# Writing the second copy of k in the layers' attentions on ScalarE and VectorE instead of by DMA

## The chip, the core and the metric

The kernel runs on one core of a Trainium2 chip. The metric is the device time of one execution in microseconds. Engines: TensorE (PE, its weight loads PEld), VectorE (DVE), ScalarE (ACT), GpSimd (POOL) and SyncE (SP), which issues the DMAs named here.

## The reference, cut to what matters

The program computes three blocks in a row on 512 tokens of width 1024. The change touches the second block, which has two layers, and in each layer two attentions:

```python
for layer in range(2):
    h = rms_norm(x, g_mix[layer]); proj = h @ w_in[layer]
    # qa, ka, va: 8 heads of 64;  qb, kb: 8 heads of 64;  vb: 4 heads of 128
    out_a = dsa_mixer(qa, ka, va, iq, ik, iw)     # softmax over the 128 keys that the indexer picks
    out_b = diff_mixer(qb, kb, vb, lam, ...)      # softmax p0 - lam * softmax p1, then a norm
    x = x + concat(out_a, out_b) @ w_out[layer]
    ...                                           # gated feed-forward
```

In both, logits are q k^T / 8 plus a mask by chunks of 64 tokens, in float32.

## The kernel before, in words

`attend_layer` (line 1741) is one attention over 8 heads ("units"), each with 4 tiles of 128 queries: 32 steps n, with u = n // 4 and t = n % 4. It is called four times, twice per layer: first for `diff_mixer` (called the first attention here, beside `Choose`, whose `late` at line 2929 puts three MAX8 or three MATCH_REPLACE8 on VectorE at every odd step up to 23), then for `dsa_mixer` (the second attention, beside `Difference`, lines 2987 to 3077, which puts smaller pieces on VectorE and ScalarE).

**The split of q and k.** A float32 product is made in parts of reduced precision, hi and lo. TensorE transposes the q or k of one head into a PSUM bank (line 1848, four matmuls, 64 x 512 result). Then ScalarE rounds it to hi (`rounding`, line 1943) and VectorE subtracts to get lo (`rest`, line 1902). q has hi in partitions 0 to 63 and lo in 64 to 127 of one tile. k needs its hi in both halves of `k_hi`, and its lo in both halves of `k_lo`, since a score is two matmuls of 128 rows, q against k_hi (line 1866) and q against k_lo (line 1867). Split j is head j // 2, k if j is even and q if j is odd.

**Who writes the upper halves.** For head 0, line 1942 (ScalarE) and line 1901 (VectorE) write partitions 64 to 127 from PSUM as well. For heads 1 to 7, SyncE copies the lower half to the upper with two DMAs (line 1827), one when hi is there (`rounded`), one when lo is there (`rested`). The copies of odd and even heads count on `copied0` and `copied1`. At t = 0 of a unit TensorE waits for them (line 1859).

**The order.** Splits 0 to 3 run ahead of the steps in banks 5 to 7. Splits 4 to 15 are issued after the odd steps, j = 4 + n // 2 at step n (`split_after`, line 1781), all in bank 5, so split j waits for `rested` of split j - 1 (line 1845). k's splits 4, 6 .. 14 belong to n = 1, 5 .. 21, and VectorE makes their lo after the reduce of step n + 1. At step n TensorE issues the two score matmuls, the transposes of step n - 2 (line 1875), the weighting of step n - 4 (line 1888), then a split. VectorE issues the reduce of step n (line 1923, bias and row maximum), what `beside` has, a `rest`, then maybe a store and `finish` (lines 1908, 1910). ScalarE issues the store of step n - 2 (line 1816), the exponential of step n (line 1955), what `beside` has, then a `rounding`. Each engine goes through its own list in order. The reduce of step n waits for the exponential of step n - 3, and the score of step n for the reduce of step n - 3.

**SyncE's list** is: copies of head 1, then the loads of `beside` (line 2955, or line 3022: 15 small loads in the last attention), copies of heads 2 to 7, and before the copies of head 6 the load of the first weight unit of the next stage (line 698), which waits for the scores of 16 steps.

Of the kernel before, what the change touches and what calls it, by code (L numbers as in the profile page):

```python
# [9 lines left out]
F32 = mybir.dt.float32  # L10
ACT = mybir.ActivationFunctionType
AX_X = mybir.AxisListType.X

P = 128
# [362 lines left out]
DH = 64  # L377
# [1363 lines left out]
def attend_layer(core, scratch_at, ident, pr, q_at, k_at, q_split, k_hi, k_lo, v_of, bias_of, out_of, width, scale, dve_from,  # L1741
                 beside, first=None, shift=0):
# [9 lines left out]
    nc = core.nc  # L1752
# [3 lines left out]
    units = A_HEADS  # L1756
# [8 lines left out]
    def spot(u):  # L1765
        return (u + shift) % units

    def keys(n):
        return P * (n % TT + 1)
# [4 lines left out]
    def split_bank(j):  # L1774
        return core.bank(split_banks[j % 3] if j < early else 5)

    def last_on_bank(j):

        return j - 3 if j < early else early - 1 if j == early else j - 1

    def split_after(n):

        j = early + n // 2
        return j if n % 2 and j < splits else None
# [7 lines left out]
        return bank[0:DH], k_hi[0:DH, u, :], k_lo[0:DH, u, :]  # L1792

    with stage(nc, "split_turned", "rounded", "rested", "scored", "biased", "exp_done", "turned", "stored_act", "stored_dve",
               "weighed", "inverted", "out_done", "doubled_act", "doubled_dve", "copied0", "copied1", *(first.SEMS if first else ()), *beside.SEMS, starts=beside.STARTS) as (
            block, split_turned, rounded, rested, scored, biased, exp_done, turned, stored_act, stored_dve,
            weighed, inverted, out_done, doubled_act, doubled_dve, *own):
        copied, own = own[0:2], own[2:]
        if first:
            first.take(own[0:2])  # L1800
            own = own[2:]
# [15 lines left out]

        @block.sync
        def _(sp):
            for u in range(1, units):  # L1820
                if u >= 3:
                    sp.wait_ge(copied[u % 2], 32 * ((u - 1) // 2))
                if first and u == 6:
                    first.load(sp, scored)
                for ready, k in ((rounded, k_hi), (rested, k_lo)):
                    sp.wait_ge(ready, 2 * u + 1)
                    sp.dma_start(k[DH:P, spot(u), :].bitcast(F32), k[0:DH, spot(u), :].bitcast(F32)).then_inc(copied[u % 2], 16)
                if u == 1:
                    beside.on_sync(sp)
            for half in range(2):  # L1830
                sp.wait_ge(copied[half], 32 * ((units - 1 + half) // 2))
            beside.end_sync(sp)
            if first:
                first.end_sync(sp)
# [5 lines left out]
        @block.tensor  # L1840
        def _(pe):
            def split(j):
                u = j // 2
                if j >= 3:
                    pe.wait_ge(rested, last_on_bank(j) + 1)
                for t in range(TT):
                    at = (k_at, q_at)[j % 2] + DH * u
                    mm = nc.tensor.transpose(split_bank(j)[0:DH, t * P:(t + 1) * P], pr[:, t, at:at + DH], ident)
                mm.then_inc(split_turned, 1)

            for j in range(early):
                split(j)
            for n in range(steps + 4):
                if n < steps:
                    u, t, nk = n // TT, n % TT, keys(n)
                    if t == 0:
                        pe.wait_ge(rested, 2 * u + 2)
                        if u:
                            pe.wait_ge(copied[u % 2], 32 * ((u + 1) // 2))
                        else:  # L1860
                            pe.wait_ge(doubled_act, 1)
                            pe.wait_ge(doubled_dve, 1)
                    if n >= DEPTH:
                        pe.wait_ge(biased, n - DEPTH + 1)
                    q = q_split[:, spot(u), t * P:(t + 1) * P]
                    nc.tensor.matmul(core.bank(n % DEPTH)[:, 0:nk], q, k_hi[:, spot(u), 0:nk], start=True, stop=False)
                    nc.tensor.matmul(core.bank(n % DEPTH)[:, 0:nk], q, k_lo[:, spot(u), 0:nk], start=False, stop=True
                                     ).then_inc(scored, 1)
                if 2 <= n < steps + 2:
                    s = n - 2  # L1870
                    pe.wait_ge(exp_done, s + 1)
                    if s >= 2:
                        stored(pe, s - 2)
                    for k in range(0, keys(s), P):
                        mm = nc.tensor.transpose(core.bank(3 + s % 2)[:, k:k + P], pb[:, s % DEPTH, k:k + P], ident)
                    mm.then_inc(turned, 1)
                if n >= 4:
                    s = n - 4
                    u, t, g = s // TT, s % TT, s // per_bank
                    at = s % per_bank * stride  # L1880
                    stored(pe, s)
                    if s == 0:
                        beside.wait_ones(pe)
                        pe.wait_ge(rested, early)
                    if g >= 2:
                        pe.wait_ge(out_done, g - 1)
                    for c in range(t + 1):
                        mm = nc.tensor.matmul(core.bank(6 + g % 2)[:, at:at + columns],
                                              pt[:, s % DEPTH, c * P:(c + 1) * P], v_of(u, c, columns),
                                              start=(c == 0), stop=(c == t))  # L1890
                    mm.then_inc(weighed, 1)
                if split_after(n):
                    split(split_after(n))

        @block.vector
        def _(dve):
            def rest(j):
                src, hi, lo = parts(j)
                dve.wait_ge(rounded, j + 1)
                if j == 0:  # L1900
                    nc.vector.tensor_tensor(k_lo[DH:P, spot(0), :], src, hi.bitcast(F32), ALU.subtract).then_inc(doubled_dve, 1)
                nc.vector.tensor_tensor(lo, src, hi.bitcast(F32), ALU.subtract).then_inc(rested, 1)

            def finish(g):
                bank = core.bank(6 + g % 2).rearrange("p (t w) -> p t w", t=per_bank)
                f = factors[:, g % 2, 0:per_bank].unsqueeze(2)
                dve.wait_ge(weighed, per_bank * (g + 1))
                nc.vector.reciprocal(f, bank[:, :, width:width + 1]).then_inc(inverted, 1)
                dve.wait_ge(inverted, g + 1)
                nc.vector.tensor_tensor(out_of(g), bank[:, :, 0:width], f.broadcast_to([P, per_bank, width]), ALU.mult  # L1910
                                        ).then_inc(out_done, 1)

            for j in range(early):
                rest(j)
            for n in range(steps + 5):
                if n < steps:
                    u, t, nk = n // TT, n % TT, keys(n)
                    dve.wait_ge(scored, n + 1)
                    if n == 0:
                        beside.wait_bias(dve)  # L1920
                    if n >= DEPTH:
                        dve.wait_ge(exp_done, n - DEPTH + 1)
                    nc.vector.tensor_tensor_reduce(sb[:, n % DEPTH, 0:nk], core.bank(n % DEPTH)[:, 0:nk], bias_of(u, t, nk),
                                                   -scale, -PICKED, ALU.add, ALU.min, stats[:, n % 4, :]
                                                   ).then_inc(biased, 1)
                    beside.on_vector(dve, n)
                    if first:
                        first.on_vector(dve, n)
                if n and split_after(n - 1):
                    rest(split_after(n - 1))  # L1930
                if 2 <= n < steps + 2 and by_dve(n - 2):
                    store(dve, n - 2, nc.vector.tensor_copy).then_inc(stored_dve, 1)
                if n >= 5 and (n - 5) % per_bank == per_bank - 1:
                    finish((n - 5) // per_bank)

        @block.scalar
        def _(act):
            def rounding(j):
                src, hi, lo = parts(j)
                act.wait_ge(split_turned, j + 1)  # L1940
                if j == 0:
                    nc.scalar.activation(k_hi[DH:P, spot(0), :], src, ACT.Copy).then_inc(doubled_act, 1)
                nc.scalar.activation(hi, src, ACT.Copy).then_inc(rounded, 1)

            for j in range(early):
# [2787 lines left out]
```

## Time and profile before

| | us |
|---|---|
| median of 3 runs | 3281.97 (3281.41 to 3283.87) |
| the profiled execution, device time | 3286.44 |
| its span, first to last instruction | 3284.7 |
| PE busy | 3136.2 (95%) |
| DVE busy | 1728.4 (53%) |
| ACT busy | 1269.4 (39%) |
| first split of the four attentions (line 1848) | 882.0, 941.1, 1570.8, 1629.6 |
| mean granted TensorE clock | 0.975 of full speed |

A timeline row has the start in us, the duration in us, engine, line, instruction, destination and sources, shape, how many instructions it stands for, and in brackets how long the engine sat idle before and what ended that. A row of busy time by stretch has the stretch, its length, then for PE, PEld, DVE, ACT and POOL the busy time and the count, then PE's granted clock, the share of the DMA engines and GB/s. Two durations in a row can overlap by some hundredths on an engine that is pipelined, so the price of an instruction is read from its start to the next start.

### The profile page before, as it was taken

What the parts mean: (1) busy time and instruction counts of PE and PEld (TensorE: products, weight loads), DVE (VectorE), ACT (ScalarE), POOL (GpSimd) and SP (SyncE); (2) the same over time, 40 slices, a digit from 0 to 9 for tenths busy, and PEclk for the clock granted to TensorE, in tenths of its full rate; (3) what the DMA queues carried; (4) which work ended last, traced back from release to release, by engine and by line L of the source; (5) the groups of instructions that cost most, each with busy time, mean ns of one, the idle gap of its engine ahead of it and who ended that gap; (6) DMA issues with size and microseconds to landing.
All of it is one profiled execution on the core that took longest, in us unless ns stands there. A gap on an engine that the chain in (4) does not pass through costs nothing. (4 is left out here: it accounts for less than half of the span.)

```text
span 3284.7 us, 40508 instructions
## 1 busy us (share of the span) xinstructions
PE 3136.2 (95%) x15662; PEld 2624.6 (80%) x15662; DVE 1728.4 (53%) x2586; ACT 1269.4 (39%) x1804; POOL 251.8 (8%) x242
## 2 busy tenths in 40 slices
PE   8979999999989999999899999999899999899998
PEld 6768888788777888888678888788777889788887
DVE  3355666446885434368855343485456344453332
ACT  3335433333474222243653222365244555232222
POOL 0011000002200000004000000001000172000000
PEclk9979999999999999999999999899999999999998
DMA  4211232222113232222133322243224301423231
GB/s 152 91 40 40 90 102 92 87 84 95 41 49 102 91 102 90 92 90 65 36 93 94 102 90 99 68 131 101 83 97 148 132 30 52 147 91 102 90 103 51
DMA packets 181823, 290.21 MB, mean 88 GB/s; under 512 B 12029, under 2 KB 112977, under 8 KB 181162
## 3 DMA queue, kind: packets, MB, share of 16 engines
q1 hardware_dynamic: 181673, 288.18, 26.9%
q8 instruction: 98, 1.61, 0.2%
q14 instruction: 52, 0.42, 0.0%
HBM read 269.13 MB, written 10.60 MB: 85 GB/s over the span
## 5 line engine op out<-in xcount | busy, mean ns | idle before, releaser
L445 DVE TENSOR_TENSOR w_lo<-ring,w_hi 128x2048 fp32r<-128x2048 f32 (+2 forms) x220 | 500.9, 2277 | 620.2 <-ACT w_hi L439 620.0
L272 PE MATMUL psum<-h_hi,w_hi 128*128 128x512 f32 x1824 | 717.9, 394 | 2.2 <-SPq L126 1.5
L273 PE MATMUL psum<-h_lo,w_hi 128*128 128x512 f32 x1824 | 710.9, 390 | 0.0
L274 PE MATMUL psum<-h_hi,w_lo 128*128 128x512 f32 x1824 | 710.9, 390 | 0.0
L439 ACT ACTIVATE w_hi<-ring 128x2048 fp32r<-128x2048 f32 (+2 forms) x220 | 415.8, 1890 | 678.5 <-PE psum L274 667.7
L272 PE MATMUL psum<-s_hi,w_hi 128*128 128x512 f32 x1088 | 430.9, 396 | 20.2 <-DVE work L915 7.5
L274 PE MATMUL psum<-s_hi,w_lo 128*128 128x512 f32 x1088 | 428.4, 394 | 0.0
L273 PE MATMUL psum<-s_lo,w_hi 128*128 128x512 f32 x1088 | 426.2, 392 | 0.0
L272 PEld LDWEIGHTS psum<-h_hi,w_hi 128*128 128x128 f32 x1824 | 343.1, 188 | 82.5 <-issue 10.1
L273 PEld LDWEIGHTS psum<-h_lo,w_hi 128*128 128x128 f32 x1824 | 343.1, 188 | 72.6 <-issue 2.4
L274 PEld LDWEIGHTS psum<-h_hi,w_lo 128*128 128x128 f32 x1824 | 343.0, 188 | 72.0
L272 PE MATMUL psum<-w_hi,h_hi 128*128 128x512 f32 (+2 forms) x736 | 288.7, 392 | 3.3 <-DVE h_lo L2637 2.3
L274 PE MATMUL psum<-w_hi,h_lo 128*128 128x512 f32 (+2 forms) x736 | 280.8, 382 | 0.0
L273 PE MATMUL psum<-w_lo,h_hi 128*128 128x512 f32 (+2 forms) x736 | 280.5, 381 | 0.0
L533 DVE TENSOR_TENSOR s_lo<-work,s_hi 128x1024 fp32r<-128x1024 f32 x64 | 78.3, 1224 | 343.7 <-ACT s_hi L527 343.6
L272 PEld LDWEIGHTS psum<-s_hi,w_hi 128*128 128x128 f32 x1088 | 206.0, 189 | 65.6 <-DVE work L915 8.0
L274 PEld LDWEIGHTS psum<-s_hi,w_lo 128*128 128x128 f32 x1088 | 205.6, 189 | 46.8
L273 PEld LDWEIGHTS psum<-s_lo,w_hi 128*128 128x128 f32 x1088 | 206.0, 189 | 45.4
L527 ACT ACTIVATE s_hi<-work 128x1024 fp32r<-128x1024 f32 (+1 forms) x64 | 67.7, 1059 | 419.2 <-PE psum L274 406.9
L272 PEld LDWEIGHTS psum<-w_hi,h_hi 128*128 128x128 f32 x736 | 140.8, 191 | 30.2 <-issue 5.0
L273 PEld LDWEIGHTS psum<-w_lo,h_hi 128*128 128x128 f32 x736 | 140.8, 191 | 25.8 <-issue 2.4
L274 PEld LDWEIGHTS psum<-w_hi,h_lo 128*128 128x128 f32 x736 | 140.4, 191 | 26.3
(472 smaller groups left out, 3822.6 us busy)
## 6 DMA issues: line engine op xcount, KB each, us to landing
ring<-in_w_in SPq DMA_DIRECT2D x66, 1024.0 KB, 5.0
ring<-in_w_up SPq DMA_DIRECT2D x44, 1024.0 KB, 5.1
ring<-in_w_down SPq DMA_DIRECT2D x33, 1024.0 KB, 4.9
ring<-in_w_gate SPq DMA_DIRECT2D x22, 1024.0 KB, 5.3
ring<-in_w_ffn_in SPq DMA_DIRECT2D x22, 1024.0 KB, 5.0
ring<-in_w_out SPq DMA_DIRECT2D x16, 1024.0 KB, 5.0
ring<-in_w_ffn_down SPq DMA_DIRECT2D x11, 1024.0 KB, 4.8
residual<-sum_rows SPq DMA_DIRECT2D x16, 256.0 KB, 5.7
```

Of the source, the lines that this page charges most:

```text
L272: nc.tensor.matmul(bank, l_hi, r_hi, start=start, stop=False)
L273: nc.tensor.matmul(bank, l_hi, r_lo, start=False, stop=False)
L274: return nc.tensor.matmul(bank, l_lo, r_hi, start=False, stop=stop)
L439: self.core.nc.scalar.activation(hi, self.core.raw(s, a)[:, :, 0:n], ACT.Copy).then_inc(r.rounded[s], 1)
L445: self.core.nc.vector.tensor_tensor(lo, self.core.raw(s, a)[:, :, 0:n], hi.bitcast(F32), ALU.subtract).then_inc(r.split[s], 1)
L527: self.core.nc.scalar.activation(self.core.s_hi[:, s, :, :], self.src[:, bass.ds(4 * c + 2 * half, 2), :], ACT.Copy).then_inc(self.source_ ...
L533: return self.core.nc.vector.tensor_tensor(self.core.s_lo[:, s, :, :], self.src[:, bass.ds(4 * c + 2 * half, 2), :], self.core.s_hi[:, s, ...
```

## The change

The upper halves of k are written from PSUM for every head, and the 28 pairs of DMAs (7 in each of four attentions) are gone, with their two semaphores and waits. TensorE now waits for `doubled_act` and `doubled_dve` at t = 0. SyncE's list is the loads of `beside` and the weight unit.

```diff
         def _(sp):
-            for u in range(1, units):
-                if u >= 3:
-                    sp.wait_ge(copied[u % 2], 32 * ((u - 1) // 2))
-                if first and u == 6:
-                    first.load(sp, scored)
-                for ready, k in ((rounded, k_hi), (rested, k_lo)):
-                    sp.wait_ge(ready, 2 * u + 1)
-                    sp.dma_start(k[DH:P, spot(u), :].bitcast(F32), k[0:DH, spot(u), :].bitcast(F32)).then_inc(copied[u % 2], 16)
-                if u == 1:
-                    beside.on_sync(sp)
-            for half in range(2):
-                sp.wait_ge(copied[half], 32 * ((units - 1 + half) // 2))
+            beside.on_sync(sp)
+            if first:
+                first.load(sp, scored)
             beside.end_sync(sp)
...
                     if t == 0:
                         pe.wait_ge(rested, 2 * u + 2)
-                        if u:
-                            pe.wait_ge(copied[u % 2], 32 * ((u + 1) // 2))
-                        else:
-                            pe.wait_ge(doubled_act, 1)
-                            pe.wait_ge(doubled_dve, 1)
+                        pe.wait_ge(doubled_act, u + 1)
+                        pe.wait_ge(doubled_dve, u + 1)
...
             def rest(j):
                 src, hi, lo = parts(j)
                 dve.wait_ge(rounded, j + 1)
-                if j == 0:
-                    nc.vector.tensor_tensor(k_lo[DH:P, spot(0), :], src, hi.bitcast(F32), ALU.subtract).then_inc(doubled_dve, 1)
+                if j % 2 == 0:
+                    nc.vector.tensor_tensor(k_lo[DH:P, spot(j // 2), :], src, hi.bitcast(F32), ALU.subtract).then_inc(doubled_dve, 1)
                 nc.vector.tensor_tensor(lo, src, hi.bitcast(F32), ALU.subtract).then_inc(rested, 1)
...
             def rounding(j):
                 src, hi, lo = parts(j)
                 act.wait_ge(split_turned, j + 1)
-                if j == 0:
-                    nc.scalar.activation(k_hi[DH:P, spot(0), :], src, ACT.Copy).then_inc(doubled_act, 1)
+                if j % 2 == 0:
+                    nc.scalar.activation(k_hi[DH:P, spot(j // 2), :], src, ACT.Copy).then_inc(doubled_act, 1)
                 nc.scalar.activation(hi, src, ACT.Copy).then_inc(rounded, 1)
```

## Rows read from the trace of the kernel before

**Rows 1.** Who waited for whom, both attentions of layer 0: us, times, longest.

```profile
ACT work L1955 <- DVE work L1923: 24.7, 40, 1.2
...
PEld psum L1848 <- DVE second_k_lo L1902: 7.3, 10, 2.1
```

**Rows 2.** Busy time by stretch: length, PE, PEld, DVE, ACT, POOL, clock, DMA, GB/s.

```profile
900.50:907.00 6.50, 5.84 (x46) 5.08 (x44) 6.43 (x22) 3.93 (x10) 0.00 (x0) 1.00 0.17 42
...
954.00:960.50 6.50, 6.18 (x51) 5.68 (x50) 6.15 (x17) 5.27 (x13) 0.00 (x0) 1.00 0.18 42
```

**Rows 3.** Timeline, layer 0, first attention: start, us, engine, line, instruction.

```profile
904.12 0.68 DVE L1923 CUSTOM_DVE_ANT_0 work<-psum,work 128x512 f32<-128x512 f32 x1
...
908.77 0.58 ACT L1943 ACTIVATE second_k_hi<-psum 64x512 fp32r<-64x512 f32 x1
...
910.10 0.68 DVE L1902 TENSOR_TENSOR second_k_lo<-psum,second_k_hi 64x512 fp32r<-64x512 f32 x1
...
910.70 0.15 DVE L1908 RECIPROCAL work<-psum 128x2 f32<-128x2 f32 x1
...
911.23 0.68 DVE L1923 CUSTOM_DVE_ANT_0 work<-psum,work 128x512 f32<-128x512 f32 x1
...
932.12 0.29 DVE L1923 CUSTOM_DVE_ANT_0 work<-psum,work 128x128 f32<-128x128 f32 x1 [0.59 <-PE psum L1867]
```

**Rows 4.** Timeline, start of the same attention, ScalarE and VectorE.

```profile
883.25 0.59 ACT L1943 ACTIVATE second_k_hi<-psum 64x512 fp32r<-64x512 f32 x1
...
883.74 0.58 ACT L1943 ACTIVATE second_q<-psum 64x512 fp32r<-64x512 f32 x1
...
883.87 0.68 DVE L1901 TENSOR_TENSOR second_k_lo<-psum,second_k_hi 64x512 fp32r<-64x512 f32 x1 [5.72 <-ACT second_k_hi L1943]
...
884.59 0.68 DVE L1902 TENSOR_TENSOR second_k_lo<-psum,second_k_hi 64x512 fp32r<-64x512 f32 x1
```

**Rows 5.** Timeline, layer 0, second attention, ScalarE and VectorE.

```profile
953.78 0.58 ACT L1943 ACTIVATE second_k_hi<-psum 64x512 fp32r<-64x512 f32 x1
...
954.56 0.67 DVE L1902 TENSOR_TENSOR second_k_lo<-psum,second_k_hi 64x512 fp32r<-64x512 f32 x1
...
955.88 0.72 ACT L1955 ACTIVATE work<-work 128x512 f32<-128x512 f32 x1 [0.60 <-DVE work L1923]
...
957.64 0.68 DVE L1902 TENSOR_TENSOR second_q<-psum,second_q 64x512 fp32r<-64x512 f32 x1 [0.28 <-ACT second_q L1943]
...
973.73 0.58 ACT L1943 ACTIVATE second_k_hi<-psum 64x512 fp32r<-64x512 f32 x1
...
974.34 0.68 DVE L1902 TENSOR_TENSOR second_k_lo<-psum,second_k_hi 64x512 fp32r<-64x512 f32 x1 [0.23 <-ACT second_k_hi L1943]
...
979.97 0.57 ACT L1943 ACTIVATE second_k_hi<-psum 64x512 fp32r<-64x512 f32 x1
...
981.20 0.67 DVE L1902 TENSOR_TENSOR second_k_lo<-psum,second_k_hi 64x512 fp32r<-64x512 f32 x1
```

**Rows 6.** The copies of line 1827, their users, and what line 1866 waited for.

```profile
909.42 0.46 SPq L1827 DMA_DIRECT2D second_k_hi<-second_k_hi  x1
...
918.31 0.31 PE L1866 MATMUL psum<-second_k_hi,second_q 128*128 128x128 f32 x1
...
DMA to landing us min/median/max: 2.2/2.2/4.1
...
1641.53 0.59 SPq L1827 DMA_DIRECT2D second_k_lo<-second_k_lo  x1
...
1645.73 0.19 PEld L1866 LDWEIGHTS psum<-second_k_hi,second_q 128*128 128x128 f32 x1 [1.20 <-issue]
...
  issue: 2.2, 2
```

**Rows 7.** Busy time by stretch, columns as in group 2: the clock falls.

```profile
888.00:890.00 2.00, 2.00 (x8) 1.43 (x7) 2.00 (x8) 1.35 (x5) 0.00 (x0) 0.50 0.29 66
...
887.50:894.00 6.50, 5.89 (x35) 4.77 (x36) 6.44 (x22) 5.13 (x12) 0.00 (x0) 0.74 0.29 76
```

More of the change, by code:

```diff
@@ L1794, in attend_layer @@
     with stage(nc, "split_turned", "rounded", "rested", "scored", "biased", "exp_done", "turned", "stored_act", "stored_dve",
-               "weighed", "inverted", "out_done", "doubled_act", "doubled_dve", "copied0", "copied1", *(first.SEMS if first else ()), *beside.SEMS, starts=beside.STARTS) as (
+               "weighed", "inverted", "out_done", "doubled_act", "doubled_dve", *(first.SEMS if first else ()), *beside.SEMS, starts=beside.STARTS) as (
             block, split_turned, rounded, rested, scored, biased, exp_done, turned, stored_act, stored_dve,
             weighed, inverted, out_done, doubled_act, doubled_dve, *own):
-        copied, own = own[0:2], own[2:]
         if first:
```

## The prediction

> **What bounds the kernel now.** The page shows TensorE busy for 95% of the span, but the change touches only the four attentions, some 60 us each of 3285, so I read those stretches alone. First, who waited for whom: in the two attentions of layer 0, ScalarE's exponentials waited 40 times for VectorE's reduce, 24.7 us in all, and TensorE's splits waited ten times for VectorE's lo of k, 7.3 us [rows 1]. The loop of TensorE, VectorE and ScalarE goes round through VectorE. Second, busy time by stretch: in the first attention VectorE is busy 6.43 of 6.50 us and TensorE 5.84; in the second VectorE 6.15, TensorE 6.18, ScalarE 5.27 [rows 2]. So in the first attention VectorE is the bound, and in the second none has much room. Third, the timeline of the first attention: the reduce of a unit's last tile starts at 904.12 and again at 911.23, a period of 7.1 us per head in which VectorE has no idle time that the view names; its first long wait for TensorE after the picking has ended comes at 932.12, 0.59 us [rows 3]. What is put on VectorE there comes out at the end one for one. Last, the DMA rows, for what the copies cost now [rows 6].
>
> **Removed: 56 copies.** There are 28 of k_hi and as many of k_lo. They run beside all engines. The hi copy issued at 909.42 is for head 5 (split 10, step 13), whose first score, step 20, comes at 918.31 [rows 6]: 9 us ahead of need, against a landing of 2.2 us. So for nearly every head the copy is worth nothing on the path. The exception is the last attention, where the copies of head 2 stand behind 15 small loads in SyncE's queue: the lo copy is issued at 1641.53, the longest landing of that attention is 4.1 us, sum 1645.6, and TensorE's first score of that head starts at 1645.73 after 1.20 us in which the weight load waited for nothing that the view names [rows 6]. All of line 1866's idle of that kind is 2.2 us in two entries, and I take the pair (weight load and matmul) to be this one event. I take 1.1 us gained, with 0 and 1.2 as its ends. Of SyncE's list nothing gets later: the loads of `beside` and the weight unit move ahead of the copies, the latter still behind its wait for 16 steps of scores. Two semaphores and SyncE's waits at the end go; their conditions are long met, so I put 0.
>
> The Trainium skill (DMA: Bandwidth & Descriptors, "Rules for kernel authors") advises to issue a DMA early and wait for it late, so that its fixed cost is overlapped. The landing of 2.2 us and the lead of 9 us [rows 6] agree, and by that rule too nothing but the one late head is won.
>
> **Added on VectorE: 28 subtracts of 64x512 from PSUM.** The same instruction pair exists for head 0: the upper-half subtract starts at 883.87, the next at 884.59, so 0.72 us, with a duration of 0.68 [rows 4]. From the lo of k at 910.10 to what follows at 910.70 it is 0.60 [rows 3]. The second of two adjacent ones does not start under the shadow of a short read, so I take 0.71 and keep 0.60 as the low end.
> - First attention, 7 heads: head 1's lies in the splits ahead of the steps, where VectorE runs without a gap and everything later hangs on it; the other six lie at steps 2, 6 .. 22, all in the saturated part. 7 x 0.71 = 5.0 us, low end 7 x 0.60 = 4.2.
> - Second attention: also 5.0 if it all comes through. The path is: lo of k, then the reduce of the next step, then the exponential, which waits 0.60 us for it (955.88), then ScalarE without a gap to the rounding of q, for which VectorE waits 0.28 us (957.64) [rows 5], then TensorE, which waits for that lo. So a later reduce makes the whole turn later. Low end: where TensorE's next split came 0.3 us after lo of k, that much could be swallowed in four of seven heads, 4.2 - 1.2 = 3.0.
>
> **Added on ScalarE: 28 roundings.** Start to start is 0.49 us (883.25, 883.74) [rows 4]. The new one stands ahead of the lower half's, and VectorE waits for the latter before both subtracts, so hi is 0.48 us later. In the first attention it is hidden: rounding ends at 908.77 + 0.57 = 909.34 and the subtract starts at 910.10 [rows 3], 0.76 us of room; were VectorE free earlier, this cover would go. In the second attention the room between the end of rounding and the subtract is, for splits 4, 6 .. 14: 0.40, 0.21, 0.12, 0.04, 0.03 and 0.66 us. The second, fifth and sixth can be read from [rows 5] (953.78 + 0.57 against 954.56; 973.73 + 0.58 against 974.34, which even waited 0.23; 979.97 + 0.57 against 981.20). What exceeds the room is 0.08 + 0.27 + 0.36 + 0.44 + 0.45 + 0 = 1.6 us, as VectorE's start is put off. Part of the 0.45 is swallowed by a TensorE that had 0.3 us in hand there, so I take 1.3; the ends are 0 and 1.6. TensorE's own new waits are met before `rested` of q is, which it waits for anyway.
>
> **The sum.** First attentions 2 x 5.0 = 10.0, second 2 x (5.0 + 1.3) = 12.6, less 1.1: +21.5 us. The profiled execution is 3286.44 us with a span of 3284.7, so 1.7 lies around the span and it would be 3307.9; it is 4.5 above the median of the runs. Against the median 3281.97 the change gives 3303.5 us. With all low ends it is 2 x 4.2 + 2 x 3.0 - 1.2 = +13.2 (3295.2), with all high ends 2 x 5.0 + 2 x 6.6 = +23.2, and with the clock below +30.
>
> **Rivals.**
> (a) The second attention hides its part. Its engines are less full, and a wait that the view puts down to VectorE may have slack behind it. Then only the first attentions pay: 2 x 4.2 to 2 x 5.0, less 1.2, so +7 to +9, near 3290. Against it: the exponential and the split both wait for VectorE in that stretch [rows 5], and TensorE cannot make up what it lost in a ring of waits. Chance 0.14.
> (b) The clock falls once more. At the start of the attention, after TensorE's gaps, the granted clock is 0.50 of full speed from 888 to 890, that is 1.2 instead of 2.4 GHz [rows 7]. Now VectorE's subtracts make these gaps longer. If TensorE dropped inside each attention another time, at the loss of the first fall (6.5 us at a mean of 0.74 [rows 7], so 1.7 us of clock), the four would add 6.8: about 3310. Against it: between the starts the loop keeps TensorE busy 5.84 of 6.50 us [rows 2], 90%, and 0.7 us more on a head of 7.1 leaves 82%. Chance 0.07. The Trainium skill (TensorE: Matmul & The Clock Gate, "HAM oscillation") describes such re-throttling in kernels whose waits come back in every tile; by it the extra waits of each head would be the danger, and the trace so far shows the drop at the starts only.
> (c) Not slower. This is the case in which the copies, not VectorE, held TensorE at the start of units: a wait for several semaphores is put down to one, and `copied` could be the true one at line 1866. It decides once the copies' landing costs as much as the added work. Its price, from the one event seen, is up to 1.2 us a head; if it held for 19 of the 28 heads the 22.6 us added would be paid back, and the time would be 3282, or at all 28 (-33.6 + 22.6) 3271. Against it: the lead of 9 us [rows 6], and line 1866 shows that idle only once. Chance 0.05.
>
> That the change doesn't do what it says can hardly be: each instruction named in it must run.
>
> **How the numbers follow.** My case has 0.74, its own range 3295 to 3306. The predicted time is its value, 3303.5. The range 3292 to 3309 takes in the low ends, the upper part of (a), and most of (b)'s way up; some 0.15 is left out. The smallest difference that a measurement of this kernel can tell is about 0.2%, 6.6 us. Slower by more than this: my case, (b), and most of (a), whose 3290 lies just above 3288.6: 0.92. Within it: the rest of (a) and most of (c): 0.07. Faster: 0.01.
>
> **What would show each step.** In the profile after, the period of the first attention's reduces is 7.8 us instead of 7.1, and line 1901 has 32 instructions of 0.68 us; the stretch from the first attention's first split to the second's is 59.1 + 5 = 64 us. In the second attention VectorE's upper-half subtract starts at once when the rounding ends, and the stretch is longer by 6. Line 1866's idle is gone and the last attention is nearly as long as its twin in layer 0. It would be wrong if the second attention grew by under 3 us (a), if rows within an attention show a clock of 0.50 past its first 12 us (b), or if the period stays 7.1 us.

## The result, and the profile after

The changed kernel takes 3314.33 us (median of 4 runs, 3308.21 to 3315.41) against 3281.69 (4 runs, 3279.06 to 3283.87) for the kernel before beside it: ratio 1.0093, 95% interval 1.008 to 1.0105, that is +26 to +34 us. It is slower, as forecast, but the forecast of 3303.5 was too low and its range ended at 3309. The profiled execution took 3315.41 us with a span of 3313.6, which is 28.9 us more than the span before.

I measure each attention from the start of its first split to the start of its last `finish` multiply. (The lengths come from the timeline: line 1848 or 1838 on TensorE, line 1910 or 1897 on VectorE.)

| us | first, layer 0 | second, layer 0 | first, layer 1 | second, layer 1 |
|---|---|---|---|---|
| before | 57.84 | 55.45 | 57.82 | 56.34 |
| after | 63.47 | 63.30 | 63.87 | 64.30 |
| growth | 5.63 | 7.85 | 6.05 | 7.96 |
| forecast | 5.0 | 6.3 | 5.0 | 6.3 - 1.1 = 5.2 |

The growths sum to 27.5 of the 28.9 us. Outside the attentions the two executions also differ: the first split starts at 883.86 instead of 882.0. A second profiled execution (below) starts it at 880.91, so that part is no effect of the change. What the change costs lies inside the four attentions.

The first attention of layer 0 after the change, VectorE's timeline, to be held against [rows 3]:

```profile
907.13 0.09 DVE L1910 DVE_READ_ACCUMULATOR2_ANT work<- 128x1 f32 x1
907.25 0.68 DVE L1888 TENSOR_TENSOR second_k_lo<-psum,second_k_hi 64x512 fp32r<-64x512 f32 x1
907.97 0.68 DVE L1889 TENSOR_TENSOR second_k_lo<-psum,second_k_hi 64x512 fp32r<-64x512 f32 x1
908.58 0.15 DVE L1895 RECIPROCAL work<-psum 128x2 f32<-128x2 f32 x1
...
915.07 0.08 DVE L1910 DVE_READ_ACCUMULATOR2_ANT work<- 128x1 f32 x1
915.19 0.69 DVE L1888 TENSOR_TENSOR second_k_lo<-psum,second_k_hi 64x512 fp32r<-64x512 f32 x1
```

The accumulator's read starts at 907.13 and again at 915.07, a period of 7.94 us where I forecast 7.8; before it was 7.10. From that read to the reciprocal it is 1.45 us. Before, the one subtract took 0.60 of this path, from 910.10 to 910.70 [rows 3]. So the new subtract costs 0.85 and not 0.71, though its duration is the 0.68 that I expected. The extra lies in two places: it starts 0.12 us after the read instead of with it, and the next one starts 0.72 after it instead of 0.60.

Not every added subtract costs that much. Head 1's stands ahead of the steps, right behind q's of head 0, which writes partitions 64 to 127 as well:

```profile
887.16 0.68 DVE L1889 TENSOR_TENSOR second_q<-psum,second_q 64x512 fp32r<-64x512 f32 x1
887.77 0.68 DVE L1888 TENSOR_TENSOR second_k_lo<-psum,second_k_hi 64x512 fp32r<-64x512 f32 x1
```

There the step is 0.61. So the first reduce of the attention comes 0.60 us later than before, each of the six heads behind it takes 0.84 more, and 0.60 + 6 x 0.84 = 5.64 is the growth of the first attention of layer 0.

Who waited for whom in both attentions of layer 0 (window from 883 to 1012), against [rows 1]:

```profile
ACT work L1942 <- DVE work L1910: 29.6, 35, 1.8
PEld psum L1838 <- DVE second_k_lo L1889: 18.3, 14, 2.1
...
DVE second_k_lo L1888 <- ACT second_k_hi L1930: 11.5, 7, 5.7
```

ScalarE's waits for the reduce are up from 24.7 to 29.6 us, those of the splits for the lo of k from 7.3 to 18.3. The third row is the wait that I forecast for the second attention: VectorE's upper-half subtract waits for the rounding. (Of its 11.5 us, 5.7 and 2.7 are the waits at the start of the two attentions, which the kernel before has too. New are 3.0 us in five heads of the second attention, 0.3 to 1.0 each.) How late the rounding is shows in ScalarE's and VectorE's timeline there, against [rows 5]:

```profile
963.10 0.59 ACT L1929 ACTIVATE second_k_hi<-psum 64x512 fp32r<-64x512 f32 x1
...
963.72 0.59 ACT L1930 ACTIVATE second_k_hi<-psum 64x512 fp32r<-64x512 f32 x1
...
964.34 0.68 DVE L1888 TENSOR_TENSOR second_k_lo<-psum,second_k_hi 64x512 fp32r<-64x512 f32 x1 [0.49 <-ACT second_k_hi L1930]
```

From the upper rounding to the lower it is 0.62 us, not the 0.49 that I took from [rows 4]. That group holds one instruction too few: the 0.49 is the step from the lower half's rounding of k to q's, both in partitions 0 to 63.

The last forecast was on line 1866, now 1853. Its list of waits, from the query of that line:

```profile
its engine sat idle before it (us, times) until:
  DVE second_q L1889: 1.4, 4
```

The "issue" entry of [rows 6] is gone, so the wait for head 2's copies is gone. Yet the last attention is the longest of the four. Busy time and clock by stretch, columns as in [rows 2]:

```profile
953.00:955.00 2.00, 0.69 (x5) 0.46 (x5) 1.91 (x6) 0.20 (x2) 0.00 (x0) 0.86 0.03 8
955.00:957.00 2.00, 2.00 (x9) 1.73 (x8) 1.25 (x10) 1.65 (x5) 0.00 (x0) 0.50 0.00 0
957.00:959.00 2.00, 0.87 (x4) 0.27 (x2) 1.61 (x5) 1.46 (x4) 0.00 (x0) 0.79 0.00 0
...
1657.00:1659.00 2.00, 1.95 (x9) 1.72 (x10) 1.64 (x12) 1.31 (x4) 0.00 (x0) 0.64 0.14 40
1659.00:1661.00 2.00, 0.80 (x3) 0.22 (x1) 1.19 (x3) 1.80 (x5) 0.00 (x0) 0.50 0.00 0
1661.00:1663.00 2.00, 1.61 (x8) 1.50 (x9) 1.13 (x4) 1.02 (x2) 0.00 (x0) 0.50 0.00 0
1663.00:1665.00 2.00, 2.00 (x14) 2.00 (x13) 1.89 (x6) 1.08 (x4) 0.00 (x0) 0.65 0.00 0
```

A full-speed row is 1.00 and 1.2 GHz is 0.50, so the time at the lower level is twice what the row's clock lacks. In layer 0 that is 2 x 2 x (0.14 + 0.50 + 0.21) = 3.4 us. In the last attention it is 2 x 2 x (0.36 + 0.50 + 0.50 + 0.35) = 6.8 us. Before the change, the last attention had 3.4:

```profile
1634.00:1636.00 2.00, 1.30 (x9) 1.08 (x8) 1.94 (x10) 0.65 (x2) 0.00 (x0) 0.87 0.33 76
1636.00:1638.00 2.00, 2.00 (x7) 1.25 (x6) 1.49 (x8) 1.75 (x5) 0.00 (x0) 0.50 0.64 189
1638.00:1640.00 2.00, 1.97 (x15) 1.81 (x15) 1.34 (x6) 1.71 (x4) 0.00 (x0) 0.78 0.38 95
```

The first attention of layer 1 changed too. Before, its clock was at full speed throughout; after, it stood at 0.50 for 3.4 us, from 10.3 us behind its start. Before, then after:

```profile
1570.55:1628.40 57.85, 48.14 (x368) 42.18 (x368) 50.91 (x167) 37.99 (x82) 6.33 (x12) 1.00 0.15 35
...
1585.84:1649.70 63.86, 49.64 (x368) 43.76 (x368) 56.24 (x173) 42.92 (x89) 6.34 (x12) 0.97 0.02 3
```

The head in which it fell takes 7.82 us from one first reduce to the next, and its twin in layer 0 takes 7.40. These 0.42 us are what the growth of 6.05 has over 5.63.

### The profile page after: what moved, and what is told of

Its sections match the earlier page's. It is cut to its first block and busy times, and to the rows that moved or that the text cites. A ratio compares the mean times of both kernels' runs of the same rounds, so it can differ in the third digit from the quotient of the medians.

```text
span 3313.6 us, 40512 instructions
## 1 busy us (share of the span) xinstructions
PE 3140.8 (95%) x15662; PEld 2627.4 (79%) x15662; DVE 1749.9 (53%) x2614; ACT 1289.9 (39%) x1832; POOL 251.6 (8%) x242
```

## The experiments

The texts on record speak of theory H. It says that an instruction whose output lies in the other half of the partitions than the output before it can't overlap with the one before it, and that this is what made the added subtract dearer than 0.71. [Rows 3] had no instruction of that kind. [Rows 4] had one, but it followed an idle time, so that only the cost behind it could show. The line-by-line timeline of before had the full one, which I had not looked at: the subtract for q writes partitions 64 to 127.

```profile
913.62 0.08 DVE L1923 DVE_READ_ACCUMULATOR2_ANT work<- 128x1 f32 x1
913.74 0.68 DVE L1902 TENSOR_TENSOR second_q<-psum,second_q 64x512 fp32r<-64x512 f32 x1
914.45 0.17 DVE L1908 RECIPROCAL work<-psum 128x2 f32<-128x2 f32 x1
```

It costs 0.83 us from the read to the reciprocal, against 0.60 for the lo of k.

### The changed kernel again

No edit. It shows which differences between traces are noise.

> The changed kernel once more, for a second profile. In the first one the first attentions grew by 5.6 and 6.0 us, the second ones by 7.8 and 8.0 us, 27.4 in all, and the stretch ahead of the first attention by 1.9 us. Theory 1 (the added instructions alone explain the attentions): the period of the first attention is 7.94 us again and the four stretches grow by 27 us within 1.5 us; the 1.9 us ahead of them, where the change has no instruction, comes out differently. Theory 2 (part of it is an accident of TensorE's clock): in the last attention of the first profile the granted clock stood at 0.50 for some 6.8 us instead of 3.4 as in its twin; if that is an accident, the last attention is about 1 us shorter here, if it belongs to the longer gaps it is seen again.

3313.46 us (4 runs, 3312.22 to 3314.69), ratio 1.0088 [1.0071, 1.0105]. The attentions took 63.45, 63.26, 63.91 and 64.21 us: all four are within 0.1 us of the first execution, the longer stretch at half clock in the last one too. So inside an attention a tenth of a us can be read from one profile. Whole times can't be compared as finely: those of before alone went from 3279.1 to 3290.5 over all runs.

### The added subtract alone, writing either half

To the kernel before, with its copies, a subtract is added per k whose result goes into a spare buffer that nothing reads:

```diff
+    spare = core.work(..., T)
...
                 if j == 0:
                     ...
+                elif j % 2 == 0:
+                    nc.vector.tensor_tensor(spare[0:DH], src, hi.bitcast(F32), ALU.subtract).then_inc(doubled_dve, 1)
                 nc.vector.tensor_tensor(lo, src, hi.bitcast(F32), ALU.subtract).then_inc(rested, 1)
```

`spare[0:DH]` is the same half as the lower lo; the second kernel has `spare[DH:P]` and nothing else changed.

> The kernel before with all its copies, and one more VectorE subtract of 64x512 from PSUM ahead of lo of k for heads 1 to 7, whose result goes to spare memory in partitions 0 to 63 and is not used. Theory H (an output that starts in the other half of the partitions than the engine's last output costs about 0.12 us, twice per upper-half subtract, there and back): this one has no such switch, so the first attention's period goes from 7.10 to 7.70 us. Theory S (the subtract costs 0.71 us in any place, the other 0.13 is VectorE waiting for the late rounding): 7.81 us. With neither, and any extra subtract at 0.84: 7.94 us.

> The same kernel, but the unused result goes to partitions 64 to 127 of the spare memory. ScalarE is as in the kernel before, so no rounding is late. Theory H: period 7.94 us, as in the changed kernel. Theory S: 7.81 us, as in the kernel with the result in partitions 0 to 63. In the second attentions I expect 4.5 to 6 us each over the kernel before (7 x 0.84 = 5.9 if nothing is swallowed).

The first attentions took 62.03 and 62.04 us in the same half, 63.44 and 63.45 in the other. The periods are 7.70 and 7.94. Timeline of VectorE, same half:

```profile
909.65 0.08 DVE L1926 DVE_READ_ACCUMULATOR2_ANT work<- 128x1 f32 x1
909.65 0.68 DVE L1904 TENSOR_TENSOR work<-psum,second_k_hi 64x512 f32<-64x512 f32 x1
910.25 0.67 DVE L1905 TENSOR_TENSOR second_k_lo<-psum,second_k_hi 64x512 fp32r<-64x512 f32 x1
910.85 0.15 DVE L1911 RECIPROCAL work<-psum 128x2 f32<-128x2 f32 x1
```

Other half:

```profile
913.08 0.08 DVE L1926 DVE_READ_ACCUMULATOR2_ANT work<- 128x1 f32 x1
913.20 0.69 DVE L1904 TENSOR_TENSOR work<-psum,second_k_hi 64x512 f32<-64x512 f32 x1
913.91 0.68 DVE L1905 TENSOR_TENSOR second_k_lo<-psum,second_k_hi 64x512 fp32r<-64x512 f32 x1
914.52 0.15 DVE L1911 RECIPROCAL work<-psum 128x2 f32<-128x2 f32 x1
```

The kernels differ in nothing else. The subtract costs 0.60 us in the same half (909.65 to 910.25) and 0.84 in the other: 0.12 ahead (913.08 to 913.20) and 0.12 behind (0.71 or 0.72 to the next start instead of 0.60). Both of my ends were real prices of real instructions, but 0.60 was that of the wrong half and 0.71 that of half the effect. I had gone up to 0.71 because two subtracts stand side by side. That costs nothing of its own: in the same half the second starts 0.60 behind the first.

A rival is that any instruction is dear that reads PSUM partitions 0 to 63 and writes 64 to 127, whatever stood before it. The lines of head 1 above speak against it: the subtract at 887.77 is of that kind and started 0.61 behind another of that kind. In the same-half run the spare subtract at that place writes partitions 0 to 63 behind q's in 64 to 127, and there the step is 0.72 (890.16 to 890.88). So it is the change of half that costs.

The Trainium skill (VectorE: DVE Perf Modes, "Two Vector instructions with no wait between them") states that a Vector instruction is held until the earlier ones have finished if its output starts in another quadrant (group of 32 partitions) than the last output into the same memory did, or one of its inputs in another quadrant than the last read of that memory. The page calls this a model. By that rule the upper-half subtract is held, and the lower-half one behind it again; the trace agrees, with 0.12 us for each hold.

The second attentions of the same-half run are no measure of the half. The clock was at 0.50 for 10.2 us in one (954.5 to 964.8), and in the other for 3.4 us, but late, from 1681.5; they took 61.18 and 60.14 us, against 60.56 and 60.39 with the other half. Nor is the whole time, of which there is one run each: 3306.96 us in the same half and 3303.42 in the other, the other way round than the attentions, which sum to about 2.5 us less in the same half. Its first attention began 5.0 us later, where the two kernels are the same.

### Each engine's half of the change alone

The first kernel has the change on VectorE's side, and copies k_hi by DMA as before; the second has it on ScalarE's side, and copies k_lo. The diff is of the first; the second mirrors it.

```diff
-                for ready, k in ((rounded, k_hi), (rested, k_lo)):
+                for ready, k in ((rounded, k_hi),):
...
-                            pe.wait_ge(copied[u % 2], 32 * ((u + 1) // 2))
-                        else:
-                            pe.wait_ge(doubled_act, 1)
-                            pe.wait_ge(doubled_dve, 1)
+                            pe.wait_ge(copied[u % 2], 16 * ((u + 1) // 2))
+                        pe.wait_ge(doubled_act, 1)
+                        pe.wait_ge(doubled_dve, u + 1)
...
-                if j == 0:
-                    nc.vector.tensor_tensor(k_lo[DH:P, spot(0), :], ...
+                if j % 2 == 0:
+                    nc.vector.tensor_tensor(k_lo[DH:P, spot(j // 2), :], ...
```

> Half of the change: the upper half of k's lo is written by VectorE, that of hi is copied by DMA as before. Theory H: the first attention's period is 7.94 us and its stretch grows by 5.5 to 6 us, all of the change's growth there, since VectorE is the bound and ScalarE has room. Theory S: 7.81 us, growth 5.0. For the second attentions: if the late hi costs what the rooms of the trace say (0.74 us late against rooms of 0.03 to 0.66), this half alone grows each by 5 to 5.9 us of the 7.8; if ScalarE's part is nothing, by 7.8.

> The other half of the change: the upper half of k's hi is written by ScalarE, that of lo is copied by DMA as before. VectorE has no new instruction. First attention: period 7.10 us, growth under 0.5 us, if the late hi (0.62 us, or 0.74 with a switch of halves on ScalarE too) fits in the room of 0.76 us; if the room was overrated, 7.1 to 7.3 us. Second attentions: the sum over the rooms 0.40, 0.21, 0.12, 0.04, 0.03, 0.66 at 0.74 us late is 3.0 us, at 0.48 late (my prediction's figure) 1.6 us. If only the subtracts mattered, 0.

There is one run of each. Growth over the kernel before, in us; for the last attention over the 55.42 us that it takes without its queue wait (the run of the loads, below):

| | first, layer 0 | second, layer 0 | first, layer 1 | last |
|---|---|---|---|---|
| VectorE's half (3305.36 us) | 5.60 | 5.01 | 5.76 | 4.77 |
| ScalarE's half (3292.68 us) | 0.32 | 3.09 | 0.34 | 3.04 |
| sum | 5.92 | 8.10 | 6.10 | 7.81 |
| both, the change (3314.33 us) | 5.63 | 7.85 | 6.05 | 8.88 |

Three attentions are the sum of the halves to within 0.3 us. In the last, the change costs 1.1 us more than its halves. ScalarE's half alone has 3.4 us at half clock in it, as before; VectorE's half alone has none (which is why its 4.77 is below the 5.01 of layer 0); with both it is 6.8. I put the 1.1 us down to the clock. The change's own two second attentions fit: the last is 1.0 us longer than its twin, and 0.94 of it lies in two heads, those of the longer stretch (7.09 and 7.38 us from first score to first score, against 6.76 and 6.77). Other runs fit as well. In the three kernels whose last attention had 6.8 us at half clock and its twin 3.4 (the change, ScalarE's spare rounding in the same half, and the change with q swapped, both below) it was 1.0, 1.2 and 1.1 us longer than its twin; with the halves alone, the loads moved, and the spare writes to the other half, where it had 3.4 us or none, it was shorter by 0.04 to 0.27. (The kernel before and the one with q swapped alone have the queue wait in it and don't count here; the subtract in the same half had its clock disturbed in both second attentions.) This is a match over traces and not an experiment on the clock.

### ScalarE's added rounding, writing either half

As with the subtract, but `nc.scalar.activation(spare[0:DH], src, ACT.Copy)` ahead of the lower rounding, and `spare[DH:P]` in the second kernel.

> The kernel before with all copies, and one more ScalarE rounding of 64x512 from PSUM ahead of hi of k for heads 1 to 7, its result unused and written to partitions 0 to 63 of spare memory. Theory H for ScalarE (the step from one rounding to the next is 0.62 us when the first writes the other half, 0.49 when both write the same): from its start to the start of hi 0.49 us. If the 0.62 us comes from two instructions that read the same PSUM bank, 0.62 here too. Second attentions under H: growth about 1.6 us each, otherwise 2.3.

> The same, with the unused result in partitions 64 to 127. Theory H: 0.62 us from its start to the start of hi, and about 0.12 us more ahead of it; hi is 0.74 us later than in the kernel before, and the second attentions grow by up to 3.0 us each. If the half makes no difference, all is as with partitions 0 to 63.

Timeline of ScalarE, same half:

```profile
912.34 0.51 ACT L1958 ACTIVATE work<-work 128x256 f32<-128x256 f32 x1 [0.84 <-DVE work L1924]
912.76 0.57 ACT L1945 ACTIVATE work<-psum 64x512 f32<-64x512 f32 x1
913.23 0.58 ACT L1946 ACTIVATE second_k_hi<-psum 64x512 fp32r<-64x512 f32 x1
```

Other half:

```profile
910.60 0.51 ACT L1958 ACTIVATE work<-work 128x256 f32<-128x256 f32 x1 [0.84 <-DVE work L1924]
911.13 0.59 ACT L1945 ACTIVATE work<-psum 64x512 f32<-64x512 f32 x1
911.75 0.59 ACT L1946 ACTIVATE second_k_hi<-psum 64x512 fp32r<-64x512 f32 x1
```

ScalarE pays the same way: the exponential's step is 0.53 instead of 0.42, the rounding's 0.62 instead of 0.47. From the exponential, hi comes 1.15 us after it instead of 0.89. The second attention of layer 0 grew by 1.53 us in the same half and by 3.02 in the other, the first one by nothing and by 0.29. (There is one run each, 3290.76 and 3295.1 us.) The last attentions don't show this difference: they took 58.17 and 58.33 us. In the same half it had 6.8 us at half clock, in the other 3.4, so it is no measure of the half. Against my rooms of 0.40, 0.21, 0.12, 0.04, 0.03 and 0.66, a hi that is 0.47 late leaves 1.6 us, and one that is 0.11 + 0.62 = 0.73 late leaves 0.33 + 0.52 + 0.61 + 0.69 + 0.70 + 0.07 = 2.9. Both match. The method of rooms was right and the lateness that I put in was that of the wrong half. And since the rooms were already used up, nearly all of the 0.26 us more went through.

The copy's own cost cancels between the two kernels. They and the ScalarE half of the change agree in the second attention (3.02 and 3.09), so giving up the hi copies gained nothing there that this could show.

### The small loads behind the last copies

```diff
-                if u == 1:
+                if u == units - 1:
                     beside.on_sync(sp)
```

> The kernel before with one line moved: SyncE issues the small loads of the stage beside after the copies of head 7 instead of after those of head 1. Theory Q (in the last attention head 2's copies wait behind the 15 small loads, and TensorE waits 1.1 us for them): line 1866's idle of the kind that the view calls issue is gone, the last attention's stretch is 0.9 to 1.2 us shorter and as long as that of layer 0, the other three stay the same. Rival: that idle has another cause, and the stretch stays. The time changes by 1 us in 3282 either way, under what five rounds can tell (0.998 to 1.001).

3285.44 us (11 runs) against 3282.15 (15 runs), ratio 1.0005 [0.9996, 1.0014]. The first three attentions are unchanged (57.83, 55.46 and 57.85 us), the last is 55.42 instead of 56.34. The lo copy of head 2 starts at 1638.36, not at 1641.53 [rows 6]:

```profile
1637.53 0.46 SPq L1827 DMA_DIRECT2D second_k_hi<-second_k_hi  x1
1638.36 0.46 SPq L1827 DMA_DIRECT2D second_k_lo<-second_k_lo  x1
```

Line 1866 has no "issue" entry any more. So that idle was the copies' wait, worth 0.92 us; I took 1.1. It is a gain in its place, and too small to be seen in the total.

### q's halves swapped

If the price is for changing halves, it can be cut in the kernel before. A score sums q's hi and lo against both halves of k, so q may have its lo below and its hi above:

```diff
-            return bank[0:DH], q_split[0:DH, u, :], q_split[DH:P, u, :]
+            return bank[0:DH], q_split[DH:P, u, :], q_split[0:DH, u, :]
```

The three kernels are this edit on before, this with the loads moved as above, and this on the changed kernel.

> The kernel before, with q's hi in partitions 64 to 127 and its lo in 0 to 63 (the score sums over both, so the result is the same). No instruction is added or taken away, only q's two writes change halves. Theory H (each change of the output's half costs about 0.12 us on VectorE and about as much on ScalarE, and nothing else about the upper half does): VectorE now never writes the upper half after head 0's k, so two changes per head go, 0.24 us: the period in the first attention falls from 7.10 to 6.86, each first attention by 1.5 to 1.9 us; ScalarE's two changes per head are new and lie under its room of 0.76 us there. In the second attention VectorE's gain and ScalarE's loss are about equal: between -1.5 and +1. Sum -3 to -6 us, ratio 0.9982 to 0.999. The rival, that the upper half itself is slow to write or that the additional 0.12 us belonged to the position of the added subtract in the list: period 7.10, total the same.

> The kernel before with q's halves swapped and the loads of beside behind the last copies of SyncE's list. The gains of both edits are in different attentions and should add: first attentions -1.5 to -1.9 us each, last attention another -0.9; -4 to -7 us in all, ratio 0.998 to 0.999. If the clock fall of the last attention doubles, as it did in the changed kernel, 1 us of it is given back.

> The changed kernel with q's halves swapped. By theory H the period of the first attention falls from 7.94 to 7.70: seven or eight heads at 0.24, so -1.5 to -1.9 us in each first attention; ScalarE, with an added rounding and now four changes of half per head, has less than 0.1 us of its room left, so the period may stay at up to 7.75. In the second attention ScalarE is already late for k, and the gain is 0 to 1.5 us. Sum -3 to -6 us: about 3309. By the rival: 3314, as the changed kernel.

On before: 3284.37 us (11 runs) against 3286.8 (21 runs), ratio 0.9995 [0.9986, 1.0004]. The period is 6.97, not the 6.86 of my expectation, and the first attentions took 57.20 and 57.18 us, 0.64 less each, where I expected 1.5 to 1.9; the second attention of layer 0 got 0.13 us longer, the last one 0.44 shorter (55.91). Timeline of VectorE around q's subtract:

```profile
912.20 0.08 DVE L1923 DVE_READ_ACCUMULATOR2_ANT work<- 128x1 f32 x1
912.31 0.68 DVE L1902 TENSOR_TENSOR second_q<-psum,second_q 64x512 fp32r<-64x512 f32 x1
912.92 0.15 DVE L1908 RECIPROCAL work<-psum 128x2 f32<-128x2 f32 x1
```

The cost behind is gone (0.61 instead of 0.71), the one ahead has stayed (0.11), though the output now lies in the same half as the output before. What now lies in the other half is an input, q's hi. Theory H, which I wrote for outputs alone, left inputs out. The rule of the Trainium skill quoted above (VectorE: DVE Perf Modes, "Two Vector instructions with no wait between them") counts inputs too; this trace agrees, with 0.11 us. The rival, that nothing would change, is refuted as well. That it is the change from the last read, and not inputs in two different halves within one instruction, no run here separates.

With the loads moved too: 3282.02 us (11 runs), ratio 0.9988 [0.9979, 0.9997]. Against the runs of the kernel before beside it that is 1 to 7 us less, but in the other comparisons the kernel before had medians of 3281.69, 3283.17 and 3282.15. The trace doesn't show a gain: the first attentions took 57.19 and 57.18 us, but the second ones 57.19 and 57.06, and the four together are 1.2 us longer than before. In the second ones the clock fell a second time:

```profile
970.37:971.37 1.00, 0.52 (x5) 0.33 (x3) 0.01 (x1) 0.94 (x4) 0.00 (x0) 1.00 0.96 332
971.37:972.37 1.00, 0.27 (x3) 0.27 (x4) 0.97 (x3) 0.98 (x2) 0.00 (x0) 1.00 0.99 410
972.37:973.37 1.00, 0.70 (x6) 0.39 (x3) 0.82 (x4) 0.99 (x2) 0.00 (x0) 1.00 0.53 213
973.37:974.37 1.00, 0.77 (x6) 0.77 (x7) 0.97 (x4) 1.00 (x4) 0.00 (x0) 0.94 0.00 0
974.37:975.37 1.00, 1.00 (x5) 0.81 (x4) 0.63 (x2) 1.00 (x4) 0.00 (x0) 0.50 0.00 0
```

The swap alone, in its own profile, has a gap of the same shape:

```profile
968.32:969.32 1.00, 0.52 (x5) 0.33 (x3) 0.01 (x1) 0.94 (x4) 0.00 (x0) 1.00 0.93 340
969.32:970.32 1.00, 0.27 (x3) 0.27 (x4) 0.97 (x3) 0.98 (x2) 0.00 (x0) 1.00 1.00 414
970.32:971.32 1.00, 0.71 (x6) 0.39 (x3) 0.82 (x4) 0.99 (x2) 0.00 (x0) 1.00 0.57 229
971.32:972.32 1.00, 0.77 (x8) 0.77 (x8) 0.97 (x4) 1.00 (x4) 0.00 (x0) 1.00 0.00 0
972.32:973.32 1.00, 1.00 (x10) 0.87 (x9) 0.63 (x2) 1.00 (x4) 0.00 (x0) 1.00 0.00 0
```

TensorE was busy for the same 0.52, 0.27, 0.7 and 0.77 us of four in both, and the clock fell in one and not in the other; the head in which it fell took 9.21 us instead of 7.6. So whether such a gap costs 1.6 us can't be read from TensorE's busy time in it. Whether this version is faster than the kernel before is not shown.

On the changed kernel: 3310.39 us (4 runs, 3307.43 to 3314.19), ratio 1.0076 [1.0059, 1.0092], near the expected 3309 but not told apart from 1.0088. The period is 7.81 instead of 7.94, the same 0.13 and not the expected 0.24, and the first attentions took 62.90 and 63.55 us, 0.57 and 0.33 less where I expected 1.5 to 1.9. The one of layer 1 had 6.8 us at half clock, its twin 3.4. The second attentions took 63.65 and 64.74 us, 0.35 and 0.44 longer than after the change. The reason may be that ScalarE, already late for k, now changes half for q as well; I did not separate that.

On ScalarE, this kernel also settles whether the change of half costs or the upper half itself: ahead of the steps the rounding of q, now in partitions 64 to 127, starts at 882.21, and k's into the same half at 882.71, 0.50 us later. With the swap on the kernel before, where k's rounding at that place goes to partitions 0 to 63, it is 0.62 (882.69 to 883.31).

## Why the prediction was right in sign and too low

Against the forecast of +21.5, the four attentions gave +27.5. By its steps:

- **What bounds.** Right. In the first attention what was put on VectorE came out at the end one for one: the period grew by 0.84 with the price of the subtract, and by 0.60 when that price was 0.60.
- **The subtract's price, 0.71.** This step failed. It measured 0.84 in six of seven heads, and 0.60 in head 1, where q's subtract before it writes the same half: 5.63 instead of 5.0 in each first attention, +1.3 us of the error.
- **VectorE in the second attention, 5.0.** 5.01 and 4.77, though 7 x 0.84 would be 5.9. So some 0.9 us is absorbed there. The term came out nearly right by luck, as the two errors cancel: -0.2.
- **ScalarE, hidden in the first attention by a room of 0.76.** Right, and closer than it looked: with 0.73 late the period was still 7.14 instead of 7.10, and the whole attention 0.3 longer.
- **ScalarE in the second attention, 1.3.** This step failed most. It measured 3.09 and 3.04: +3.5 us. The rooms were right, the lateness was 0.73 and not 0.48, and the high end of 1.6 had the same wrong lateness in it, so the range missed as well.
- **The gain of 1.1 in the last attention.** Its mechanism was right and it measured 0.92: +0.2.
- **The clock, rival (b), 0.07; put at 0 in the sum.** Partly came true. In the last attention the stretch at half clock lasted 6.8 us instead of 3.4, in both executions of the changed kernel, and goes with the 1.1 us that the halves don't explain. The gain at line 1866 is given back in the same attention. In the first attention of layer 1 a stretch of 3.4 us is new, also in both executions, and goes with 0.4 us. Both reach past the first 12 us of their attention (to 13.4 and 13.7), which the prediction had named as the sign of (b), but no attention had a second fall and the price was 1.5 us and not 6.8.

These are 1.3 - 0.2 + 3.5 + 0.2 + 1.1 + 0.4 = 6.3, and the second attention of layer 0 was 0.25 us below the sum of its halves: 6.0, which is 27.5 - 21.5.

Rival (a) fell: the second attentions grew more than the first. Rival (c) fell: the only copies that held TensorE were the pair already seen. The step that made the range miss is the same in both engines: the price of an added instruction that changes half. My low and high ends were taken from rows with the right line, shape and duration, and with another half as output, or with an idle time ahead that hid half of the effect. The duration of 0.68 us is the same in every case; the price is only in the distance between starts.

Not tried: writing the lower half first on both engines, so that hi is not late. ScalarE's upper rounding would then come while VectorE reads the same PSUM bank; what that does, no run here shows. What sets the length of the stretch at half clock in the last attention also stays open. It was 0 and 3.4 us with the halves of the change alone, and no run varied TensorE's gaps alone.

## What to carry to other kernels

Take the price of an added instruction from the starts of its neighbours, at a place where its engine does not idle, and from one that reads and writes the same partitions. An instruction in the other half than those on both sides of it cost 0.24 us more here on VectorE and 0.26 on ScalarE, 40% to 55% on top of 0.60 and 0.47; one that followed another in the same upper half did not pay the part ahead of it. Moving a copy from DMA onto engines is worth it only where TensorE is seen to wait for the copy: here the copies of one head were on the path, for 0.92 us, and reordering the queue removed that wait, though the total could not be told apart. Before work is put ahead of a hand-over between engines, list the room at each hand-over; what exceeds it comes through.

## What the runs showed of the hardware that I had not expected

- A change of partition half costs 0.12 us on VectorE each way, between instructions of 64x512 that otherwise overlap, and an input in the other half is enough (0.11). Two in a row in the upper half overlap as two in the lower do (0.61).
- ScalarE does the same: 0.11 us ahead and 0.15 behind, and 0.50 from one rounding in the upper half to the next.
- Two gaps of TensorE that were equal to 0.01 us in busy time by 1 us slices, in two kernels, were followed once by a fall to the lower clock (1.6 us lost) and once by none.
